# Index query sums moved under the modulation weight stream, with a split accumulation, and index keys made in two halves

### What is the reference?

```python
mod = jax.nn.silu(c) @ w_ada + b_ada
shift, scale, gate = jnp.split(mod, 3, axis=-1)
h = _rms_norm(x, g_norm) * (1.0 + scale[:, None, :]) + shift[:, None, :]
proj = h @ w_in                      # q_idx: 16 heads x 64; k_idx: 64; w_idx: 16 columns
q_idx = q_idx.reshape(B, L, IDX_HEADS, IDX_DIM)
k_idx = _rms_norm(k_idx, k_norm_idx)
# later: logits = q_idx . k_idx, score = sum over heads of w_idx * relu(logits), top_k(score)
```

### What does the change do?

The diff does five things. (1) The first eight sums stop after slice 11 (SPLIT = 12); ScalarE copies the eight fp32 partial sums to SBUF (hold). (2) The second eight sums then take their slices 0 to 11 in one go and slices 12 to 15 one by one; after them the first eight get slices 12 to 15 in fresh banks, and VectorE adds the held partials (join). (3) The loads of slabs 4 to 7 are put after the loads of w_ada tiles 14, 17, 20 and 23, and that of the index key and index weight slab after tile 28; before, slab 4 stood after tile 27 and the others after the stream. (4) Index keys and weights of G 0 and 1 are made before the sums of G 2, those of G 2 and 3 at the old place; four token blocks of index weights share one bank and one copy. (5) Buffers move accordingly. The diff, cut to its core:

```diff
@@ definitions
+SPLIT = 12
+        partial = [RI[:, 1024 * n:1024 * (n + 1)].bitcast(F32) for n in range(8)]
@@ sp (SyncE queue)
             for n in range(8, 32):
                 load_ada(n)
-                if n == 27:
-                    load(4)
-            load(5)
+                if n in (14, 17, 20, 23):
+                    load(4 + (n - 14) // 3)
+                elif n == 28:
+                    load(8)
...
-            load_x2(0)
-            load_x2(1)
-            load_x2(2)
-            load(6)
-            load_x2(3)
-            load(7)
+            for q in range(4):
+                load_x2(q)
             for q in range(4):
                 e.wait_ge(*a_x.at(0, 4 * q + 3))
+                if q < 2:
+                    e.wait_ge(*evacuated(4 * q + 3))
                 load_x(3, q)
-            for n in range(8, 10):
-                load(n)
+            load(9)
@@ pool
             for dh in range(16):
                 e.tensor_tensor(out=x_tile(1, dh), in0=x_tile(1, dh), in1=sds[1], op=ALU.mult).then_inc(*p_x.up("xn", 1, dh))
-            for n in range(4, 8):
+            for n in range(4, 9):
                 cast(n)
@@ act
+            def hold(n):
+                e.wait_ge(*t_proj.at("part", n))
+                e.wait_ge(*a_x.at(0, n))
+                e.activation(out=partial[n], in_=PS[n], func=AF.Identity).then_inc(*a_proj.up("part", n))
...
             for dh in range(16):
                 columns(dh)
                 modulate(0, dh)
                 modulate(1, dh)
-            for n in (0, 2, 4, 6):
+                if dh in (SPLIT - 1, SPLIT):
+                    for n in range(4 * (dh - SPLIT + 1), 4 * (dh - SPLIT + 1) + 4):
+                        hold(n)
+            for n in (8, 10, 12, 14):
                 take_qi(n)
@@ dve
+            def join(n):
+                s, G = QI[n]
+                e.wait_ge(*t_proj.at("qi", s, G))
+                e.wait_ge(*a_proj.at("part", n))
+                e.tensor_tensor(out=qi_part(n), in0=PS[QI_BANK[n]].rearrange("p (a q) -> p a q", a=16), in1=partial[n].rearrange("p (a q) -> p a q", a=16),
+                                op=ALU.add).then_inc(*v_proj.up("qi", s, G))
...
+            take_late(9)
+            take_late(11)
+            join(0)
+            take_late(13)
+            join(1)
+            take_late(15)
+            for n in range(2, 8):
+                join(n)
+            sum_squares(1, 6)
+            e.wait_ge(*p_const.at("ki"))
+            take_wi(0)
+            sum_squares(6, 8)
             for G in (2, 3):
...
+                if G == 2:
+                    take_wi(1)
                 for dh in range(16):
                     normalize(G, dh)
                     if dh >= 2 and dh % 2 == 0:
                         modulate(G, dh - 1)
+                    if (G, dh) == (2, 5):
+                        scale_ki(0)
                 modulate(G, 15)
+                if G == 2:
+                    scale_ki(1)
@@ pe
-            for dh in range(16):
+            for dh in range(SPLIT):
                 for n in range(8):
...
-            for n in range(8, 13):
-                single(n)
+            for n in range(8, 16):
+                e.wait_ge(*p_cast.at(QI[n][0], 1))
+                bank_free(n)
+                for dh in range(SPLIT):
+                    one(n, dh)
+            for dh in range(SPLIT, 16):
+                for n in range(8, 16):
+                    s, G = QI[n]
+                    if s == 4:
+                        e.wait_ge(*a_x.at(G, dh))
+                    one(n, dh)
+            for n in range(8):
+                e.wait_ge(*evacuated(n + 8))
+                for dh in range(SPLIT, 16):
+                    one(n, dh)
...
+            e.wait_ge(*p_cast.at(8, 1))
+            ki(0, evacuated(4))
+            wi(0, evacuated(2))
+            ki(1, evacuated(5))
+            kin(0, evacuated(6))
+            wi(1, evacuated(3))
             total(2)
-            for n in (13, 14, 15):
-                single(n)
             by_rows(16)
+            kin(1, evacuated(7))
             single(20)
             total(3)
...
+            ki(2, evacuated(28))
+            wi(2, evacuated(26))
+            ki(3, evacuated(29))
+            kin(2, evacuated(30))
+            wi(3, evacuated(27))
+            kin(3, evacuated(31))
```

More of the change, by code:

```diff
@@ L426, in build_nc @@
         Wvz = W_t[:, 4096:8192].rearrange("p (r a n) -> p r a n", r=2, a=16)
-        slabs = W + [t.rearrange("p (a n) -> p a n", a=16) for t in (EX[:, 0:2048], EX[:, 2048:4096], mask_t[:, 0:2048], mask_t[:, 2048:4096])]
-        wki = M[:, 2048:4096].rearrange("p (a n) -> p a n", a=16)
-        wwi = bmT_t[:, 0:256].rearrange("p (a n) -> p a n", a=16)
+        slabs = W + [t.rearrange("p (a n) -> p a n", a=16) for t in (EX[:, 0:2048], EX[:, 2048:4096], M[:, 0:2048], M[:, 2048:4096])]
+        wki = mask_t[:, 0:2048].rearrange("p (a n) -> p a n", a=16)
+        wwi = mask_t[:, 8192:8448].rearrange("p (a n) -> p a n", a=16)
         early = [hT_t[:, 8192 * i:8192 * (i + 1)].rearrange("p (a t) -> p a t", a=4)[:, :, 0:1024].bitcast(F32) for i in range(4)]
@@ L436, in build_nc @@
         wfold = RI[:, 14336:14848].bitcast(F32).rearrange("p (a h) -> p a h", a=16)
-        wtok = RI[:, 14848:15360].bitcast(F32).rearrange("p (a h) -> p a h", a=16)
+        wtok = M[:, 4096:4608].bitcast(F32).rearrange("p (a h) -> p a h", a=16)
         gtf = RI[:, 15360:15616].bitcast(F32)
@@ L449, in build_nc @@
         mtok = M[:, 1536:3712]
-        qbuf = (P_t[:, :], M[:, 0:2048], M[:, 2048:4096], bmT_t[:, :])
-        qib = {(0, 0): qbuf[0], (0, 1): qbuf[1], (1, 0): qbuf[2], (1, 1): qbuf[3], (1, 2): qbuf[0], (0, 2): qbuf[1], (1, 3): qbuf[0], (0, 3): qbuf[1]}
+        qbuf = (P_t[:, :], mstage[:, 0:2048], bmT_t[:, :], mask_t[:, 2048:4096])
+        qib = {(1, 0): qbuf[0], (1, 1): qbuf[1], (0, 0): qbuf[2], (0, 1): qbuf[3], (1, 2): qbuf[0], (0, 2): qbuf[1], (1, 3): qbuf[2], (0, 3): qbuf[3]}
+        partial = [RI[:, 1024 * n:1024 * (n + 1)].bitcast(F32) for n in range(8)]
         yb = [M[:, 3712 + 512 * i:3712 + 512 * (i + 1)] for i in range(4)]
@@ L471, in build_nc @@
         xsq = [mask_t[:, 4096 + 2048 * i:4096 + 2048 * (i + 1)].bitcast(F32) for i in range(2)]
+        kisq = yt_t[:, 1024:1536]
+        kisd = junk_t[:, 0:1024].bitcast(F32)
         xsum = [sqt_t[:, :].bitcast(F32), yt_t[:, 0:1024].bitcast(F32)]
@@ L558, in slab_free @@
         def slab_free(n):
-            if n < 6:
+            if n < 8:
                 return []
-            if n < 8:
+            if n == 8:
                 return [v_ada.at(31)]
-            if n == 8:
-                return [d_qs[1][0].at(), d_qs[1][1].at()]
             p, i = divmod(n - 9, 4)
@@ L583, in evacuated @@
             s, G = QI[n]
-            return (v_proj if n < 8 and n % 2 else a_proj).at("qi", s, G)
+            return (v_proj if n < 8 or (n < 16 and n % 2) else a_proj).at("qi", s, G)
         def qi_part(n):
@@ L593, in qi_reuse @@
             s, G = QI[n]
-            return [d_qs[c][g].at() for c, g in {(1, 2): [(0, 0)], (0, 2): [(0, 1)], (1, 3): [(1, 2)], (0, 3): [(0, 2)]}.get((s // 4, G), [])]
+            return [d_qs[c][g].at() for c, g in {(1, 2): [(1, 0)], (0, 2): [(1, 1)], (1, 3): [(0, 0)], (0, 3): [(0, 1)]}.get((s // 4, G), [])]
         def scale_slot(*user):
@@ L702, in sp @@
                 load(n)
-            for c in range(2):
-                e.wait_ge(*d_qs[c][3].at())
+            for G in range(4):
+                for c in range(2):
+                    e.wait_ge(*d_qs[c][G].at())
             load_qi(15)
@@ L851, in pool @@
                     e.tensor_tensor(out=xsum[h], in0=xsum[h], in1=xsq[d2 % 2][:, 512 * h:512 * (h + 1)], op=ALU.add).then_inc(*p_x.up("sum", 3, d2, h))
-            for n in range(8, 10):
-                cast(n)
+            cast(9)
             for dh in (14, 15):
@@ L976, in take_qi @@
                     e.wait_ge(*free)
-                if (s, G) == (4, 1):
-                    e.wait_ge(*v_ada.at(31))
                 e.activation(out=qi_part(n), in_=PS[QI_BANK[n]].rearrange("p (a q) -> p a q", a=16), func=AF.Identity).then_inc(*a_proj.up("qi", s, G))
@@ L999, in columns, with ki_square, ki_root @@
                              scale=g2[:, dh:dh + 1]).then_inc(*a_mod.up("A", dh))
+            def hold(n):
+                e.wait_ge(*t_proj.at("part", n))
+                e.wait_ge(*a_x.at(0, n))
+                e.activation(out=partial[n], in_=PS[n], func=AF.Identity).then_inc(*a_proj.up("part", n))
+            def ki_square(tc):
+                e.wait_ge(*t_proj.at("ki", tc))
+                if tc:
+                    e.wait_ge(*t_mod.at("kin", tc - 1))
+                e.activation(out=kisq, in_=PS[4 + tc % 2], func=AF.Square).then_inc(*a_sq.up("ki", tc))
+            def ki_root(tc):
+                e.wait_ge(*t_mod.at("kin", tc))
+                if tc:
+                    e.wait_ge(*v_norm.at("ki", tc - 1))
```

(129 more changed lines are left out.)

### What does the profiler show before the change?

The page is one execution under the profiler, slowest core; times in us unless marked ns, Lnnn a source line. Parts: engine busy times, 40 slices in busy tenths (PEclk is TensorE's granted clock), DMA queues, the critical chain, the costliest instruction groups (busy, mean ns, idle before and its releaser), DMA issues.

```text
span 1863.9 us, 44994 instructions; the slowest of 8 cores (1854.3 to 1863.9 us)
## 1 busy us (share of the span) xinstructions
PE 1765.4 (95%) x13905; PEld 1114.8 (60%) x13905; DVE 1282.3 (69%) x2738; ACT 1139.8 (61%) x2282; POOL 355.5 (19%) x435
## 2 busy tenths in 40 slices
PE   6557999999999999999999999999999999999999
PEld 2213445666676666574758677687686787754444
DVE  4595721588779888788898987667765556854443
ACT  3345527788888888888888666656656666710000
POOL 1571510111212121112111541110101103410000
PEclk8878999999999999999999999999999999999999
DMA  9999341225243432423241634434433217775554
GB/s 292 329 324 312 115 125 46 70 67 91 82 70 98 84 89 59 114 53 93 55 118 35 155 87 132 133 106 128 124 84 101 60 45 167 216 229 149 157 148 141
DMA packets 168938, 236.95 MB, mean 127 GB/s; under 512 B 57602, under 2 KB 115202, under 8 KB 163074
## 3 DMA queue, kind: packets, MB, share of 16 engines
q1 hardware_dynamic: 155268, 213.10, 42.7%
q10 hardware_dynamic: 13440, 20.98, 3.1%
HBM read 197.50 MB, written 25.30 MB: 120 GB/s over the span
## 4 chain that ended last, share of the span: by engine, by line
PE 81%; DMA 6%; DVE 6%; issue 4%; SPq 2%; ACT 1%; POOL 0%; DVEq 0%; ACTq 0%; POOLq 0%
PE ps L1590 24%; PE ps L1594 20%; PE ps L1571 12%; PE ps L1634 6%; PE ps L1610 6%; PE ps L1648 6%; DMA RP<-w_ada_t 3%; PE ps L1488 2%; DMA stg<-w_in_s 2%; DVE BMX L1196 2%; PE ps L1661 2%; PE ps L1600 1%; DMA RP<-xt 1%; PE ps L1538 1%; DMA M<-yt 1%
## 5 line engine op out<-in xcount | busy, mean ns | idle before, releaser
L1594 PE MATMUL ps<-hT,W 128*128 128x512 bf16 x2048 | 503.3, 381 | 2.5 <-DVE RP L1318 1.9
L1590 PE MATMUL ps<-W,hT 128*128 128x256 bf16 x4096 | 500.0, 273 | 0.0
L1090 ACT ACTIVATE P<-ps,small 128x512 bf16<-128x512 f32 (+3 forms) x640 | 373.8, 621 | 192.8 <-PE ps L1610 140.2
L1590 PEld LDWEIGHTS ps<-W,hT 128*128 128x128 bf16 x4096 | 391.4, 98 | 63.5 <-issue 5.0
L1594 PEld LDWEIGHTS ps<-hT,W 128*128 128x128 bf16 x2048 | 192.0, 98 | 199.1 <-issue 12.4
L833 POOL CAST W<-stg 128x1024 bf16<-128x1024 f32 x128 | 136.1, 1084 | 907.6 <-PE ps L1590 407.6
L1382 DVE TENSOR_TENSOR P<-P,mask 128x512 bf16<-128x512 bf16 (+1 forms) x320 | 208.0, 678 | 121.3 <-ACT P L1090 118.5
L1410 DVE TENSOR_SCALAR_CACHE_REDUCE junk<-RI,small 128x384 uint8<-128x384 f32 (+7 forms) x196 | 282.3, 1472 | 0.6
L1136 ACT ACTIVATE RI<-ps 128x512 bf16<-128x512 f32 (+3 forms) x404 | 200.8, 541 | 37.1 <-PE ps L1648 30.6
L1634 PE MATMUL ps<-RP,P 128*128 128x129 bf16 x2176 | 190.6, 220 | 9.2 <-DVE P L1382 3.3
L1610 PE MATMUL ps<-RP 128*128 128x128 bf16 x2176 | 189.2, 219 | 0.4
(11 more groups left out here) (143 smaller groups left out, 1923.1 us busy)
## 6 DMA issues: line engine op xcount, KB each, us to landing
stg<-w_in_s SPq DMA_DIRECT2D x136, 512.0 KB, 5.5
RP<-w_ada_t SPq DMA_DIRECT2D x32, 1024.0 KB, 9.8
M<-w_ada_g SPq DMA_DIRECT2D x64, 256.0 KB, 3.6
BMX<-x SPq DMA_DIRECT2D x42, 256.0 KB, 4.6
out<-sd ACTq DMA_DIRECT2D x42, 256.0 KB, 4.7
RI<-xt SPq DMA_DIRECT2D x8, 1024.0 KB, 13.7
stg<-w_out SPq DMA_DIRECT2D x16, 512.0 KB, 6.9
M<-w_out SPq DMA_DIRECT2D x16, 512.0 KB, 7.2
```

The source lines that it names most:

```text
L1090: e.activation(out=Pt[k % 4][:, 128 * b0:512], in_=PS[n % 3][:, 128 * b0:512], func=AF.Exp, bias=biasc[:, 16 * h + v:16 * h + v + 1], scal ...
L1590: ins = e.matmul(out=bank[:, 256 * (qh // 2):256 * (qh // 2 + 1)].rearrange("p (r n) -> p r n", r=2), lhsT=hT[:, dh, tb * 128:(tb + 1) * 1 ...
L1594: ins = e.matmul(out=bank, lhsT=W[r][:, dh, :], rhs=hT[:, dh, i * 512:(i + 1) * 512], start=(dh == 0), stop=(dh == 15))
```

### What were the times without the change?

| | before |
|---|---|
| median of 3 runs | 1869.26 us (1868.02 to 1978.78) |
| profiled execution, time | 1865.43 us |
| profiled execution, span of the slowest core | 1863.9 us |
| TensorE busy in the span | 1765.4 us (95%) |
| TensorE busy, 100 to 125 us; 125 to 150 us; 150 to 175 us | 11.79; 11.44; 21.84 us |
| granted TensorE clock in the same stretches | 0.75; 0.70; 0.93 |
| DMA rate in the same stretches | 317; 334; 308 GB/s |
| VectorE's column work on w_ada | 86.2 us in 32 columns |

### Did it help?

New time over old: 1.0112, so slower.

The changed kernel took 1891.33 us (median of 4, 1890.85 to 1891.47) against 1870.8 us for the kernel before in the same comparison: a ratio of 1.0112, 95% interval 1.0097 to 1.0127, some 21 us slower. The profiled execution of before was one of its shorter ones (1865.43 us), so the two profiles lie further apart (25.8 us) than the ratio.

What follows compares the result with a forecast made beforehand. It took the w_ada stream to bound the opening up to 153.5 us, then group 2's load-to-normalize chain, then TensorE. Terms +26 - 2 - 11 and 0 gave +13 us on 1869; it predicted 1881 us, range 1865 to 1891.

Steps and rivals of the forecast that it cites:

- the later end of the modulation stream: Opening: the w_ada stream ends near 180 us, some 26 us later, through the queue's wait and added slab loads.
- the work up to token group 2: Behind the stream: x loads of group 2 lose the slab loads among them, but joins fill VectorE's time; only 2 us gained.
- TensorE's wait on token group 3: Before the main loop: the change was given 0 us for how long TensorE waits on group 3.
- the index keys: Keys and weights of two token groups move ahead of group 2's sums, where TensorE waits: about 11 us gained.
- The main cause: Load queue: slab 5 behind w_ada tile 17 waits for slab 4's cast, which follows GpSimd's 16 normalizations; VectorE and DMA starve.
- the first column behind the stall: VectorE under the stream: column 18 comes at about 130 us instead of 108.2 us.
- GpSimd's speed-up: Normalizations under the stream: GpSimd alone takes 1.26 against 3.15 us each and should end near 120 us.
- The bytes: Modulation stream: slabs 5 to 7 and the key slab, 3.6 MB at 334 GB/s, add about 11 us.
- The matmuls under the stream: Opening: matmuls moved into TensorE's idle time count as gained, but were not the limit alone; no size given.
- The case that it held to be faster: Queue's stall mostly hidden or short: delay is only 11 us of bytes, kernel near 1865 us; no chance of its own.

### Why the direction was right and the size was not

The forecast was 1881 us, 12 us slower, in a range of 1865 to 1891 us; the kernel took 1891.33 us, 21 us slower by the ratio. Its sum was +26 us for the later end of the modulation stream, -2 for the work up to token group 2, 0 for TensorE's wait on token group 3 and -11 for the index keys. That is +13 on 1869, or 1882 us, where 1881 was written.

**The main cause was seen.** The changed kernel is slower because the load of slab 5, put behind modulation tile 17 in the one in-order load queue, waits for the cast of slab 4, and GpSimd gives that cast only after 16 normalizations. The queue issues nothing for 21 us (98.0 to 119.0 us), the other loads behind it are held too, and VectorE gets no modulation tile for 16.2 to 19.1 us on every core. The same order of two loads, put into the kernel before with nothing else of the change, made it 17 us slower (1884.57 us, ratio 1.0091); taken out of the changed kernel by three casts between the normalizations, it started the main loop 19 to 20 us earlier, with five of eight times at 1870.5 to 1873.8 us and the median core 18 us faster (1867 against 1885 us). The forecast had the first column behind the stall, number 18 of 0 to 31, at about 130 us; it came at 127.8 to 131.1 us.

**GpSimd's speed-up, as said.** The forecast let GpSimd go faster once VectorE had no tile, at the 1.26 us of another GpSimd operation of the same size. Beside VectorE's columns a normalization took 3.15 us and a column 3.16 us; once VectorE had no tile a normalization did take 1.26 us, and the 16 ended at 117.9 us (forecast near 120), while a column alone took 2.29 us. The Trainium skill, "SBUF — State Buffer", section "SBUF: two separate sides", says that VectorE with two inputs in SBUF and GpSimd reading SBUF take a shared pair of ports by an exclusive lock, and that the one that comes second waits for a whole instruction. The trace fits: side by side they keep step, one normalization to one column every 3.27 us, a little less than the 3.55 us that the two would take one after the other at their own pace. So GpSimd's casts are late wherever VectorE is fed: in the run without the loads of slabs 5 to 7 they took 2.5 to 3 us in place of 1.04 us, and VectorE then waited 11.5 us for a tile later in the stream.

**The end of the stream was undersized: +26 forecast, +30.3 us measured.** After the stall the forecast let 14 tiles, two slabs and the key slab pass in about 50 us; from column 18 to the end of column 31 it took 55.4 us on the slowest core (131.06 to 186.42; before, with one slab in it, 45.3 us). The bytes were reckoned as 11 us for 3.6 MB at 334 GB/s; the stretches 125 to 150 and 150 to 175 us ran at 316 and 298 GB/s, and each slab left a wait of 4 to 6 us on VectorE. Without stall the stream ended 12.4 us later than before (163.3 against 150.9). The Trainium skill, "DMA: Bandwidth & Descriptors", section "Where 436 GB/s comes from", puts the memory side of a core's loads at about 358 GB/s; the traces stay below that: in the stretches of 25 us from 50 to 175 us, on all cores of both kernels, the highest is 343.

**The step that failed is what follows the stream: -2 us for the work up to token group 2, as its loads of x come without slab loads among them, and 0 for TensorE's wait on group 3.** Before, these stood so (TensorE and VectorE of the slowest core, timelines):

```profile
206.31 0.59 PE L1488 MATMUL ps<-hT,BMX 128*128 128x512 bf16 x2 [1.20 <-DVE hT L1212]
...
221.84 0.59 PE L1488 MATMUL ps<-hT,BMX 128*128 128x512 bf16 x2
...
275.25 1.44 PE L1648 MATMUL ps<-RI 128*128 128x512 bf16 x3 [3.45 <-DVE RI L1259]
```

```profile
162.18 0.69 DVE L1205 TENSOR_TENSOR sqt<-sqt,mask 128x512 f32<-128x512 f32 x1 [3.65 <-ACT mask L952]
...
174.29 0.69 DVE L1205 TENSOR_TENSOR sqt<-sqt,mask 128x512 f32<-128x512 f32 x1 [3.84 <-ACT mask L952]
```

Read from the slowest cores, from the last column to the last slice of token group 2 it was 55.0 us before and 56.7 us after: +1.6 in place of -2. From there to the first matmul on token group 3 it was 15.5 us before and 19.7 us after: +4.2 in place of 0.

The first of the two has two parts. The long waits for x are gone (the 3.84 us above), but VectorE now starts on the squares of group 2 only behind the eight joins, 16.5 us after the start of the last column in place of 10.9 us, and the one eats the other. And the clock was low behind the stall: on the three cores where TensorE's matmuls behind the last column ran at the full clock (32 of them in 7.07 us) the stretch was 54.3 to 54.4 us, as before (median 54.4); on the five others, where some took up to twice as long, it was 55.5 to 56.7 us. So what the forecast put at -2 came to 0, and the low clock fits the 1 to 2 us on top of it.

In the second stand two waits. The sum of squares of group 3 waits 1.70 us for VectorE, which scales the early keys first and has itself waited for their root; and the first slice of group 3 waits 1.87 us for ScalarE, which now empties three banks of query sums between the root and that slice, before one. With the keys moved back alone the first of these waits went and the second stayed. So some 8 us were missed here, next to 4 in the stream. These are sizes at the start of the main loop, which came 25.5 us later by the profiles where the sum had 13; by the times the miss is 9 us, as the profiled execution of the kernel before was one of its shorter ones.

**The keys in two halves: -11 forecast, and about right.** From the first of the late keys to the main loop it was 25.8 us before and 15.5 us after, 10.3 us less; the keys moved back alone cost 9.5 us behind the stream and 9 us of time. It is the only part of the change that was seen to pay.

**The matmuls under the stream were given no term of their own, and brought nothing that shows.** They filled TensorE's idle time as meant. No run has them alone, but with the keys moved back the stretch behind the stream took 128.1 us, 4.8 us more than before, so what is left of the change, with the low clock behind the stall, costs time there. With the stall and the bytes of slabs 5 to 7 both gone the kernel tied with the one before (1866.2 us, ratio 0.9991, interval 0.9971 to 1.0011), although the keys alone are worth 9 us: the stream ended 3 us later (153.8 us), the stretch from there to the last slice of token group 2 was some 3 us longer (why stays open), and the way from there to token group 3, where the two new waits above stand too, was 4 us longer.

**The case that it held to be faster** was a stall that is hidden or short: 11 us of bytes and a kernel near 1865 us. Its own terms, 11 - 2 - 11, give 1867 us, and the kernel with the stall taken out took 1870.5 to 1873.8 us in five of eight runs: its stream still ended 12.4 us later, and the work behind it brought back 6 us.

The account at the start of the main loop, medians of eight cores: before 274.9 us; the change without the stall and without any load of slabs 5 to 7 -1.5; loads and casts of these three slabs +7 to 8; stall +19 to 20; after 300.4 us.

### What carries over to other kernels?

- A load that has to wait should not stand ahead of a stream that must not: in an in-order queue it holds every load behind it. Before moving a load up, look up when its buffer comes free, not when its data is wanted.
- Filling the idle time of an engine pays only if that engine, or what it makes, is what the end waits for. Here TensorE was idle because the stream was the limit, so work that needed 3 MB more in the stream had to bring back more than the 7 to 8 us that those bytes cost, and did not.
- The keys of two token groups, which went from the solid part of TensorE's work into a time when it waited, kept their gain of 9 us; the load of their weights into the stream (0.66 MB) is not counted in that.

### What did the runs show of the hardware?

Slow neighbours hide in rows that look like constants: a cast of 128x1024 fp32 to bf16 on GpSimd took 1.04 us with VectorE idle or waiting and 2.5 to 3 us beside VectorE's fp32 columns, and a column took 2.29 us alone and 3.16 us beside GpSimd. A starved VectorE therefore shortened GpSimd's work from 50.3 to 38.0 us and with it the stall that starved it; in the run where slabs 5 to 7 were not loaded VectorE was fed longer, the 16 normalizations took 48.3 us again, and the casts behind them came so late that VectorE waited 11.5 us further on.

The TensorE clock can follow a stall of the loads: with TensorE idle for 20.68 us the granted clock was 0.50 from 125 to 150 us, and behind the stream four matmuls took 2.15 us in place of 1.03 us.
